# One matmul of 512 columns for w_hi in the 24 weight tiles beside the recurrence

### Which function is being tuned?

```python
h = rms_norm(x, norm_g)                      # 256 x 2048
proj = h @ w_in
... rg ... mg = _split(proj, ...)            # rg: 768 columns, mg: 3 * 2048 columns
y_r = rwkv7_branch(rs, ...)                  # the recurrence
y_r = y_r.astype(x.dtype) * jax.nn.silu(rg)
gates = jax.nn.sigmoid((mg + gate_b)...)
```

### Which lines change?

The 24 tiles take w_hi over both parts of the activations as one matmul of 512 columns into a whole bank; w_lo by hi goes into the second half. VectorE then adds the two halves into one of two new buffers, and the gate multiplies from there. The phase joins the list whose semaphore counts such additions.

```diff
-FOLDED, HALVED = ("gpool", "gelu", "conv3"), ("wout1", "wout2", "wout3")
+FOLDED, HALVED = ("rwkv", "gpool", "gelu", "conv3"), ("wout1", "wout2", "wout3")
...
+        fold_rwkv = [at("fold_rwkv0", B + 61 * K, [P, T]), at("fold_rwkv1", B + 128 * K, [P, T])]
+
         def folded(v, phase, tile, bank):
 
-            nc.vector.tensor_reduce(fold[tile.parity][:], bank[:].rearrange("p (a t) -> p t a", a=2), AX.X, ALU.add).then_inc(fold_out, 1)
+            sums = (fold_rwkv if phase == "rwkv" else fold)[tile.parity]
+            nc.vector.tensor_reduce(sums[:], bank[:].rearrange("p (a t) -> p t a", a=2), AX.X, ALU.add).then_inc(fold_out, 1)
             v.wait_ge(fold_out, tile.local(1, fold_done(phase, 1)))
-            return fold[tile.parity][:]
+            return sums[:]
...
-            nc.vector.tensor_tensor(dst, banks[tile.parity][:, 0:T], x_norm.rstd[:], ALU.mult).then_inc(gate_kept, 1)
+            sums = folded(v, "rwkv", tile, banks[tile.parity])
+            nc.vector.tensor_tensor(dst, sums, x_norm.rstd[:], ALU.mult).then_inc(gate_kept, 1)
...
-                    last = product(banks[tile.parity][:, 0:T], hx, (2 * tile.parity + kt // HALF) % RING, kt % HALF, kt, kt == 0, kt == KT - 1)
+                    bank, slot = banks[tile.parity], (2 * tile.parity + kt // HALF) % RING
+                    nc.tensor.matmul(bank[:], w_hi[:, slot, kt % HALF], both_parts(hx, kt), start=kt == 0, stop=False)
+                    last = nc.tensor.matmul(bank[:, T:], w_lo[:, slot, kt % HALF], hx[:, kt, 0], start=False, stop=kt == KT - 1)
```

More of the change, by code:

```diff
@@ L348, in product, with both_parts @@
             return nc.tensor.matmul(dst, w_lo[:, slot, j], hi, start=False, stop=last)
-        def both(moving, kt):
+        def both_parts(moving, kt):
             if moving.shape[-1] == T:
@@ L366, in wide_tile @@
                         kt = HALF * k + i
-                        nc.tensor.matmul(bank[:], w_hi[:, slot, i], both(moving, kt), start=kt == 0, stop=False)
+                        nc.tensor.matmul(bank[:], w_hi[:, slot, i], both_parts(moving, kt), start=kt == 0, stop=False)
                     for i in (j, j + 1):
```

### What does the profiler show before the change?

One profiled execution on the slowest core, in us unless ns is written; L12 is line 12 of the kernel. 1 busy time (PEld: TensorE's weight loads), 2 busy tenths in 40 slices (PEclk: granted clock), 3 DMA queues, 4 the chain that ended last, 5 costly groups with the idle time before them and its releaser, 6 DMA issues.

```text
span 3487.2 us, 72789 instructions
## 1 busy us (share of the span) xinstructions
PE 3415.9 (98%) x27182; PEld 3094.7 (89%) x27182; DVE 2446.0 (70%) x3525; ACT 1639.7 (47%) x2261; POOL 269.5 (8%) x340
## 2 busy tenths in 40 slices
PE   8999999999999999999999999999999999999997
PEld 8999988899988899998888888888899888888886
DVE  6887777866776678877656565777766865656566
ACT  6456433444444435744434343443545644434344
POOL 5000233100010000001000000020001100000002
PEclk9999999999999999999999999999999999999999
DMA  7544322255655555555555555556555565655564
GB/s 254 163 156 136 123 80 82 94 188 189 207 191 183 181 182 180 158 178 184 193 186 193 184 194 181 189 189 191 167 160 167 169 189 185 193 181 193 186 193 138
DMA packets 164990, 604.07 MB, mean 173 GB/s; under 512 B 18336, under 2 KB 18464, under 8 KB 164560
## 3 DMA queue, kind: packets, MB, share of 16 engines
q1 hardware_dynamic: 163584, 596.16, 53.0%
q10 hardware_dynamic: 1040, 3.16, 0.2%
q0 software_dynamic: 192, 2.23, 0.2%
HBM read 599.38 MB, written 2.10 MB: 172 GB/s over the span
## 4 chain that ended last, share of the span: by engine, by line
PE 87%; DVE 7%; ACT 3%; issue 2%; POOL 0%; DMA 0%; ACTq 0%; DVEq 0%; POOLq 0%
PE bank L367 40%; PE bank L370 20%; PE bank L346 8%; PE bank L348 7%; PE bank L347 7%; PE bank L1428 3%; DVE w_lo L335 2%; ACT w_hi L326 1%; POOL x_norm_acc L467 0%; DVE X L3060 0%; ACT pr L774 0%; DVE X L3064 0%; ACT L774 0%; PE bank L734 0%; DVE conv_sq L2744 0%
## 5 line engine op out<-in xcount | busy, mean ns | idle before, releaser
L326 ACT ACTIVATE w_hi<-raw 128x1024 fp32r<-128x1024 f32 x1126 | 1157.7, 1053 | 820.9 <-PE bank L370 560.7
L335 DVE TENSOR_TENSOR w_lo<-raw,w_hi 128x1024 fp32r<-128x1024 f32 x1126 | 1348.6, 1234 | 119.2 <-ACT w_hi L326 118.9
L367 PE MATMUL bank<-hid,w_hi 128*128 128x512 f32 x2048 | 643.4, 395 | 0.0
L367 PE MATMUL bank<-u,w_hi 128*128 128x512 f32 x1536 | 484.4, 397 | 0.0
L370 PEld LDWEIGHTS bank<-hid,w_lo 128*128 128x128 f32 x2048 | 384.7, 188 | 90.9
L367 PE MATMUL bank<-xh,w_hi 128*128 128x512 f32 x1312 | 413.6, 397 | 2.8 <-DVE w_lo L335 2.8
L370 PE MATMUL bank<-hid,w_lo 128*128 128x256 f32 x2048 | 402.3, 278 | 0.0
L370 PEld LDWEIGHTS bank<-u,w_lo 128*128 128x128 f32 x1536 | 289.6, 189 | 69.2
L346 PE MATMUL bank<-hx,w_hi 128*128 128x256 f32 x1088 | 316.9, 291 | 11.6 <-DVE w_lo L335 10.7
L367 PEld LDWEIGHTS bank<-hid,w_hi 128*128 128x128 f32 x2048 | 311.8, 189 | 0.1
L348 PE MATMUL bank<-hx,w_lo 128*128 128x256 f32 x1088 | 308.7, 284 | 0.2 <-issue 0.2
(11 more groups left out here) (480 smaller groups left out, 5965.9 us busy)
## 6 DMA issues: line engine op xcount, KB each, us to landing
raw<-stream SPq DMA_DIRECT2D x1126, 512.0 KB, 4.0
x_raw<-xT SPq DMA_DIRECT2D x4, 512.0 KB, 7.3
mem_raw<-memT ACTq DMA_DIRECT2D x4, 512.0 KB, 9.5
x_res<-xT POOLq DMA_DIRECT2D x1, 2048.0 KB, 8.7
out<-X SPq DMA_DIRECT2D x3, 512.0 KB, 2.7
cst<-consts SPq DMA_DIRECT2D x1, 1504.0 KB, 13.4
out<-X SPq DMA_DIRECT2D x2, 256.0 KB, 2.2
w_sb<-w ACTq DMA_DIRECT2D x1, 384.0 KB, 5.0
```

What stands on the lines that cost most here:

```text
L326: nc.scalar.activation(w_hi[:, slot], raw[:, slot], ACT.Copy).then_inc(hi_ready, 1)
L335: nc.vector.tensor_tensor(w_lo[:, slot], raw[:, slot], w_hi[:, slot].bitcast(F), ALU.subtract).then_inc(lo_ready, 1)
L367: nc.tensor.matmul(bank[:], w_hi[:, slot, i], both(moving, kt), start=kt == 0, stop=False)
```

### How long did it take before?

| what | value |
|---|---|
| time, median of 3 runs | 3489.3 us (3487.12 to 3489.74) |
| the profiled execution: time, span | 3489.03 us, 3487.2 us |
| TensorE (PE) busy over the span | 3415.9 us (98%) |
| VectorE (DVE) busy over the span | 2446.0 us (70%) |
| 420 to 480 us, in the recurrence: PE busy, DVE busy | 57.59 of 60 us, 47.55 of 60 us |
| granted clock of TensorE there | 1.00 |
| the gate's multiplication on VectorE, 24 of them | 415 to 425 ns each |

### What was expected?

TensorE was taken to bound most of the recurrence, VectorE close behind in one stretch per pair. 3489.3 us plus 5 us (about 1 us in each of five pairs), less a little for other slack, gave 3493.5 us, range 3487 to 3500.

### Did it help?

The kernel needs nearly the same time, 0.2% more.

| | before | after |
|---|---|---|
| time, median of 18 runs each, same chip | 3489.01 us | 3495.3 us |
| ratio, 95% interval | | 1.002 (1.0014 to 1.0027) |
| span of the profiled execution | 3487.2 us | 3494.0 us |

A forecast was written before the change was run, and what follows sets the result against it.

The forecast's parts named there:

- no change by a bound of 0.2%: Whole kernel: time within 0.2% of before, chance 0.72; faster by more 0.04, slower by more 0.24.
- 0.15 us of slack: Gates 0 and 1, before TensorE takes up tm: two additions delay tm by 1.4 us, TensorE about 1.2 us late.
- The additions behind gates 2 and 3 hide: Gates 2 and 3 of a pair: VectorE had waited 1.2, 0.7 and 1.3 us there, so two additions cost nothing.
- strongest way to a slower kernel: Gates 2 and 3: additions felt too, half a microsecond more for each of 12 gates, 3500 us; slower chance 0.24.
- The saving of TensorE: TensorE's weight blocks: about 0.01 us less per block, 3.8 us at the most over 24 tiles of 16 blocks.
- most of it turns into waiting: Each pair: 0.4 us saved in the first 44 blocks becomes waiting; the last 20 blocks give back 0.2 us.
- The last pair was put at zero: Last of the six pairs, which has gate 1 later: no loss counted.

### Why was the prediction nearly right, and where it was not?

The forecast was 3493.5 us and no change by a bound of 0.2%; the time is 3495.3 us where before has 3489.0 us, 0.18% slower, with an interval (0.14 to 0.27%) that reaches across the bound. Direction and range held. Some steps beneath them did not, and that the total came so near is in part luck.

The recurrence goes over six pairs of heads. Each pair is a chain of small matmuls and steps of VectorE and GpSimd, with four weight tiles beside it, and VectorE ends each tile with a gate, a multiplication that now has the addition before it.

**The main cause.** In two places of the chain TensorE waits for what the additions brought into VectorE's order. The first place, gates 0 and 1 before the steps `mt`, `kat` and `m`, made the first part of pairs 0 to 4 (up to the `kv` matmuls) 4.9 us longer; there it is the additions themselves. The second, gate 3 before the first recurrence steps, made the second part of these pairs 4.0 us longer; there it is the multiplication that reads the sum. With the 512-column form and the addition in tiles 0 and 1 alone, only the first of the two parts grew, by 5.6 us; in tiles 2 and 3 alone, only the second, by 4.1 us.

**Gates 0 and 1 were read rightly, with a slack that was not there.** The forecast took two additions of 0.72 us against 0.15 us of slack, the time from the end of `m` (buffer `tm`) to the matmul that takes it up, so a loss of 1 us a pair. Measured: 4.9 us in five pairs. In these pairs TensorE's waits for `mt` and for `bbd`, a step right behind gate 0, went from none to 5.5 us, so the wait came ahead of `tm` and not at it. The same 0.15 us stand behind `tm` in all six pairs of both kernels, also after the change, where TensorE has just waited for VectorE; so they are the time of the hand-over, and the slack was nothing. That it is the place and not the amount is shown by gate 1, addition and multiplication, moved behind the three steps: the first part was back at 152.9 us (before: 153.5), and the kernel took 3489.99 us against 3487.01, with as many additions.

**"The additions behind gates 2 and 3 hide" failed for gate 3, and not through the addition.** The forecast counted 0.69 us of addition against 0.7 us that VectorE had waited, and kept the multiplication at 0.42 us. But that multiplication used to read one input from PSUM, and now has both in SBUF, at a moment when GpSimd has just started on SBUF: 0.95 us. Gate 3 frees the bank for the recurrence steps, so TensorE waited 0.69 us for it in each of four pairs, and a further 0.25 us for GpSimd's next step; in the first pair it waited 1.3 us for that step. With the addition kept and the multiplication reading the bank again, it took 0.42 us, the second part of the pairs was back at 80.9 us (before: 80.9), and the kernel took 3491.79 us against 3487.32. It is not the buffer in SBUF as such: the six gate multiplications that met no GpSimd instruction took 0.42 or 0.43 us from it, and the 18 that began under one all ended 0.28 us after that one's end. This agrees with the Trainium skill, "SBUF — State Buffer", section "Who interferes with whom": a VectorE instruction with two SBUF inputs contends with a GpSimd instruction that reads SBUF, and one that comes second is blocked. Gate 2's addition did hide in pairs 0 to 4: with additions at gates 0, 1 and 2, gate 1 moved and tile 3 left as it was, neither part of these pairs grew (152.9 and 80.3 us). That kernel still took 3490.01 us against 3487.32; in its profiled execution the last pair was 1.6 us longer, and 2.4 us more were in the gaps of which the end of this section tells. The forecast had named the second place as its strongest way to a slower kernel, felt additions at gates 2 and 3; it was felt at gate 3, through another instruction.

**The saving of TensorE was sized too high, and hardly felt.** The forecast took 0.01 us a block from a later phase whose matmuls come in another order (two of 512 columns, then two of 256); in the recurrence a block takes 0.354 us instead of 0.360, so 2.3 us in all. That most of it turns into waiting was said; with the new matmuls alone, with no addition, the last 20 blocks of a pair gave 0.12 us (0.2 were forecast), the stretch before them gave next to nothing, and the kernel took 3486.65 us against 3487.01, which is within noise (ratio 0.9998, 0.9989 to 1.0007).

**The last pair was put at zero** because it has gate 1 later, and became 1.2 us longer, gaps taken off. There gate 2 stands where gate 3 stands in the others: its multiplication took 0.94 us beside GpSimd, and TensorE waited 0.7 us for it. Gate 1 stands before the step `krt`, for which TensorE waited 0.5 us. With additions in tiles 2 and 3 alone only the first of these waits was there, in tiles 0 and 1 alone only the second.

**What made the total smaller than its parts.** 4.9 + 4.0 + 1.2 us are 10.1 us; the merge, which follows the recurrence, came 7.3 us later. The rest is in gaps of TensorE to which the waits give no cause, 13.7 us before and 10.9 us after in the one profiled execution of each. They were 9.8 to 16.1 us over the kernels tried; with the new form in tiles 0 and 1 alone (3496.35 against 3487.01) they were 4.1 us more than with it in all four, enough to put that kernel above. The forecast did not have them, and they took part of its error back, which is the luck. The traces point at a cause. The queue that the page of the profile calls "q8 instruction" moves 16 KB at a time, in these stretches about every 4 us, and over all eight kernels 125 of the 132 gaps above 0.3 us ended 1.2 to 1.6 us after the end of such a transfer; the longest of before, 1.64 us, ended at 498.54 us, behind a transfer that ended at 497.31. So TensorE was probably out of instructions there; no run tested this.

### What carries over to other kernels?

Before moving work to an engine with a low busy share, follow its fixed order up to the point where the bottleneck takes its result, and charge each new instruction against the slack at that point: here none, beside a busy share of 70%. A short time between an engine's end and the next one's start is slack only if it shrinks when the engine is late; here the 0.15 us stayed. When a sum goes through a new buffer, cost the instruction that reads it again as well: an input that moves from PSUM to SBUF can make it wait for GpSimd, here 0.95 us instead of 0.42. A saving on TensorE counts only up to the slack of the engine it waits for next, so it is worth testing alone.

### What did the runs show of the hardware?

- The same VectorE multiplication of 128 x 256 numbers took 0.42 us with one input from PSUM in all 24 places, also where GpSimd was running. With both inputs from SBUF it took 0.42 or 0.43 us in the six places where no GpSimd instruction ran; in the 18 where one was reading SBUF at its start, it ended 0.28 us after the end of that one and took 0.44 to 0.95 us.
- One row block cost 0.360 us as three matmuls of 256 columns and 0.354 us as one of 512 and one of 256, at a granted clock of 1.00: leaving out one matmul and one weight load of three was worth 6 ns.
- VectorE's result `tm` was taken up by TensorE 0.15 us after its end in all 12 places of the kernels before and after, and 0.15 to 0.20 us after it with gate 1 moved behind it.
- TensorE had 20 to 28 gaps of up to 1.6 us to which the waits give no cause, nearly all between the 64 x 64 matmuls; their sum differed by up to 6 us between kernels that differ in a few instructions. Of the 132 above 0.3 us in eight kernels, 125 ended 1.2 to 1.6 us after the end of a 16 KB transfer on the queue "q8 instruction".
